# Second norm's rows transposed by DMA, measured first times, and W2 in order of use, in a fused transformer-layer kernel on 8 cores

### What does this kernel compute?

```python
def _latent_layer(x, c, ctx_ak, ctx_av, ctx_bk, ctx_bv, lp):
    ...
    sh1, sc1, g1, sh2, sc2, g2 = _modulation(c, w_mod, b_mod)
    h = _rmsnorm(x, n1) * (1 + sc1) + sh1
    aq, ak, av, bq, bk, bv, ga, gb = _mixer_inputs(h, w_in, qg, kg)
    ...
    a_o = _block_attention(aq, [ctx_ak | ak], [ctx_av | av])       # all 4096 + 512 keys
    b_o = _neighbourhood_attention(bq, bk, bv, ctx_bk, ctx_bv, nat_bias)
    x = x + g1 * _merge(a_o, b_o, ga, gb, w_br_a, w_br_b, w_out)
    h2 = _rmsnorm(x, n2) * (1 + sc2) + sh2                         # the second norm
    return x + g2 * _mlp(h2, w1, w2)                               # w1: 1024x4096, w2: 4096x1024
```

### Which lines change?

The 128 rows of `xm` are no longer transposed by PE into PSUM and modulated on the way out of it by DVE. As soon as they are written, SP issues a DMA transpose from SBUF into their columns of `hm`, and when all four of a tile have landed DVE scales and shifts `hm` in place. The T2 groups drop out of PE's list and out of the PSUM rotation. In the MLP, W2's first quarter is no longer requested last: the quarters are requested in the order 0, 1, 2, 3, and the two tiles of SBUF that hold quarters 0 and 3 change places. The values of the context caches are loaded as whole rows into spare tiles and spread by DVE, where they were loaded in runs of 64 numbers. The model's first times (when weights, context, bias tables and the first rows are taken to be there) are replaced.

```diff
-                self.done[("XL", k)] = end + 20.0
+                self.done[("XL", k)] = 100.0 + 4.0 * (k - 4) if k < 6 else end + (10.0 if k < 8 else 20.0)
...
-            self.done[("WM", x)] = 14.0 + 6.0 * (x // 2)
-        self.done[("WM", 8)] = 90.0
-        self.done[("CTX",)] = 50.0
-        for kind, t in (("BK", 38.0), ("BQ", 44.0), ("VQ", 60.0), ("KV", 60.0)):
+            self.done[("WM", x)] = 21.0 + 7.5 * (x // 2)
+        self.done[("WM", 8)] = 105.0
+        self.done[("CTX",)] = 66.0
+        for kind, t in (("BK", 51.0), ("BQ", 58.0), ("VQ", 84.0), ("KV", 84.0)):
...
-            cost = 1.3
+            cost = 3.0 if x == 0 else 1.3
...
-                self.done[("BIAS", j)] = now + 32.0 + 4.0 * j
+                self.done[("BIAS", j)] = now + 44.0 + 4.0 * j
...
-            if f == 2 and prev is not None:
-                out += [("T2", prev, q) for q in range(2)]
     out += [("O", 7, s) for s in range(4)]
-    out += [("T2", 7, q) for q in range(2)]
...
+        elif kind == "XM":
+            _, m, x = j[0]
+            k = 4 * self.nth[m] + x
+            self.sp(end, "TX", m, x)
+            self.done[("TX", k)] = end + 5.0
+            if x == 3:
+                self.job("dve", ("EM", m), 2.6, [("TX", k)], 1, ("EM", m))
+        elif kind == "EM":
+            self.sp(end, "HS", j[0][1])
...
                     elif kind == "CX":
+                        if x == 0:
+                            e.wait_ge(ctx_ld, 16 * 3)
+                            o = VB[:, 0:4, :, :].rearrange("p t j (e d) -> p (t j) e d", d=64)
+                            v = cwt.rearrange("p (a e d) -> p a e d", e=2, d=64)
+                            e.tensor_copy(out=o[:, :, 0, :], in_=v[:, :, 0, :])
+                            e.tensor_copy(out=o[:, :, 2, :], in_=v[:, :, 1, :])
+                            e.tensor_copy(out=VA[:, 0:4, :].rearrange("p t (e d) -> p t e d", d=64)[:, :, 0:3:2, :],
+                                          in_=cvt.rearrange("p (a e d) -> p a e d", e=2, d=64))
...
-                        for h in range(2):
-                            o = VB[:, 0:4, :, 128 * h:128 * h + 64].rearrange("p t j d -> p (t j) d")
-                            e.dma_start(out=o, in_=vbv[:, :, h, :]).then_inc(ctx_ld, 16)
-                            e.dma_start(out=VA[:, 0:4, 128 * h:128 * h + 64], in_=vav[:, :, h, :]).then_inc(ctx_ld, 16)
+                        e.dma_start(out=cwt[:, :], in_=ctvb[:, :]).then_inc(ctx_ld, 16)
+                        e.dma_start(out=cvt[:, :], in_=ctva[:, :]).then_inc(ctx_ld, 16)
...
-        def turn_xm(e, f, b):
-
-            for q in range(2):
-                for x in range(8):
-                    c, s = 4 * f + 2 * q + x // 4, x % 4
-                    ins = e.transpose(out=bankh(2 * b + q)[:, x * 128:(x + 1) * 128],
-                                      in_=xm[s][:, c * 128:(c + 1) * 128], identity=idb[:, :])
-            ins.then_inc(fill2, 1)
...
-                    for cc in range(4):
-                        c = 4 * q2 + cc
-                        ins = e.tensor_scalar(out=hm[:, c, :], in0=bankh(2 * b + cc // 2)[:, cc % 2 * 512:cc % 2 * 512 + 512],
-                                              scalar1=mods(2, c, v), scalar2=mods(3, c, v), op0=ALU.mult, op1=ALU.add)
-                    ins.then_inc(evict_t, 1)
+                    e.wait_ge(turned, 16 * (4 * n + 4))
+                    for c in range(8):
+                        ins = e.tensor_scalar(out=hm[:, c, :], in0=hm[:, c, :], scalar1=mods(2, c, v), scalar2=mods(3, c, v),
+                                              op0=ALU.mult, op1=ALU.add)
+                    ins.then_inc(hm_ready, 1)
...
                     if n >= 1:
-                        e.wait_ge(fill2, g2idx[("T2", order2[n - 1], 1)] + 1)
+                        e.wait_ge(turned, 16 * (k - 3))
                     e.tensor_scalar(out=xm[s][:, :], in0=x1[k % 2][:, :], scalar1=nw[:, 1, s:s + 1], scalar2=None,
                                     op0=ALU.mult).then_inc(xm_ready, 1)
...
+                elif st[0] == "TX":
+                    m, s = st[1:]
+                    n = nth2[m]
+                    e.wait_ge(xm_ready, 4 * n + s + 1)
+                    if s == 0 and n >= 1:
+                        e.wait_ge(hm_st, 16 * n)
+                    e.dma_start_transpose(out=hm[:, :, s * 128:(s + 1) * 128], in_=xm[s][:, :]).then_inc(turned, 16)
...
+            e.dma_start(out=W2[0][:, :, :], in_=W2d[0, :, :, :]).then_inc(w2_ld[0], 16)
+            e.wait_ge(evict_b, 80)
             e.dma_start(out=W2[1][:, :, :], in_=W2d[1, :, :, :]).then_inc(w2_ld[1], 16)
-            e.wait_ge(evict_b, 80)
+            e.wait_ge(mt_ready, 80)
             e.dma_start(out=W2[2][:, :, :], in_=W2d[2, :, :, :]).then_inc(w2_ld[2], 16)
-            e.wait_ge(mt_ready, 80)
-            e.dma_start(out=W2[3][:, :, :], in_=W2d[3, :, :, :]).then_inc(w2_ld[3], 16)
...
-                    if i == 0 and fp == 4:
-                        e.wait_ge(xm_ready, 40)
-                        for _, g, _, b, was in last_t2:
-                            free2(e, was)
-                            turn_xm(e, g2[g][2], b)
...
             e.wait_ge(fill2, g2idx[("O", 7, 3)] + 1)
-            e.dma_start(out=W2[0][:, :, :], in_=W2d[0, :, :, :]).then_inc(w2_ld[0], 16)
+            e.dma_start(out=W2[3][:, :, :], in_=W2d[3, :, :, :]).then_inc(w2_ld[3], 16)
```

More of the change, by code:

```diff
@@ L519 @@
 ORDER2 = [8, 9, 0, 1, 2, 3, 4, 5, 6, 7]
-PIECES = {"G": 8, "B": 4, "O": 8, "T2": 1}
+PIECES = {"G": 8, "B": 4, "O": 8}
 N_UNIT = 8 * 8 * 18
@@ L568, in after @@
                 self.sp(end + 0.01, "MW", 2)
-            deps = [j[4]] + ([("T2", ORDER2[self.nth[m] - 1], 1)] if self.nth[m] else [])
+            deps = [j[4]] + ([("TX", k - 4)] if k >= 4 else [])
             self.job("dve", ("BN", m, x), 2.4, deps, 1, ("BN", k))
@@ L596, in group_ready @@
             deps = [("HL", n)] + ([("FM", 8 * m + 7)] if m < 8 else [])
-        elif kind == "O":
+        else:
             deps = [("MT", m, 7)]
-        else:
-            deps = [("XM", 4 * n + 3)]
         if any(d not in self.done for d in deps):
@@ L675, in piece_of_merge @@
             self.fill, self.fill_was = got
-        if self.piece == PIECES[kind] // 2 and kind != "T2" and self.half_at + 0.35 > now:
+        if self.piece == PIECES[kind] // 2 and self.half_at + 0.35 > now:
             return False
         self.steps["pe"].append(("f", self.gi, self.piece, self.fill, self.fill_was if self.piece == 0 else None))
-        now += 1.3 if kind == "T2" else 0.444
+        now += 0.444
         self.now = now
@@ L705, in piece_of_merge @@
             self.job("dve", ("EO", self.gi, self.fill), 1.4, deps, 0, ("EO", k), self.fill)
-        else:
-            self.job("dve", ("ET", self.gi, self.fill), 2.2, [ev], 0, ("ET", m, x), self.fill)
         self.gi, self.piece, self.fill = self.gi + 1, 0, None
@@ L888, in build @@
         wm4 = [BTb[:, k * 4096:(k + 1) * 4096].rearrange("p (c n) -> p c n", c=8) for k in range(2)]
-        ckt = hT[1][:, :, :].rearrange("p c n -> p (c n)")[:, 0:2560]
+        flat = hT[1][:, :, :].rearrange("p c n -> p (c n)")
+        ckt, cvt = flat[:, 0:2560], flat[:, 2560:3072]
+        cwt = QTB[1][:, :, :].rearrange("p j n -> p (j n)")
         wm4 += [KTB[:, 2 * k:2 * k + 2, :].rearrange("p j n -> p (j n)").rearrange("p (c n) -> p c n", c=8) for k in range(2)]
@@ L1049, in p1_pe @@
                         elif kind == "CX":
-                            e.wait_ge(ctx_ld, 16 * 5)
+                            e.wait_ge(ctx_ld, 16 * 3)
                         elif kind == "T":
@@ L1367, in p1_pool @@
                     if n == 0:
-                        e.wait_ge(ones_set, 3)
                         e.dma_start(out=ckt[:, :], in_=ctk[:, :]).then_inc(ctx_ld, 16)
-                        vbv = ctvb.rearrange("p (a e d) -> p a e d", e=2, d=64)
-                        vav = ctva.rearrange("p (a e d) -> p a e d", e=2, d=64)
-                        for h in range(2):
-                            o = VB[:, 0:4, :, 128 * h:128 * h + 64].rearrange("p t j d -> p (t j) d")
-                            e.dma_start(out=o, in_=vbv[:, :, h, :]).then_inc(ctx_ld, 16)
-                            e.dma_start(out=VA[:, 0:4, 128 * h:128 * h + 64], in_=vav[:, :, h, :]).then_inc(ctx_ld, 16)
+                        e.dma_start(out=cwt[:, :], in_=ctvb[:, :]).then_inc(ctx_ld, 16)
+                        e.dma_start(out=cvt[:, :], in_=ctva[:, :]).then_inc(ctx_ld, 16)
                         e.dma_start(out=wA[:, :, :], in_=w_a.rearrange("p (c n) -> p c n", c=8)).then_inc(wA_ld, 16)
@@ L1528, in no2 @@
         def no2(kind, m, x):
-            return {"G": 8, "B": 8, "O": 4, "T2": 2}[kind] * nth2[m] + x
+            return {"G": 8, "B": 8, "O": 4}[kind] * nth2[m] + x
         s2 = ExitStack()
@@ L1566, in build @@
         fill2, fill_half, gate2 = sem("fill2"), sem("fill_half"), sem("gate2")
```

(46 more changed lines are left out.)

### What does the profiler show before the change?

One profiled execution on the slowest core, in us unless ns is written; L12 is line 12 of the kernel. 1 busy time (PEld: TensorE's weight loads), 2 busy tenths in 40 slices (PEclk: granted clock), 3 DMA queues, 4 the chain that ended last, 5 costly groups with the idle time before them and its releaser, 6 DMA issues.

```text
span 3450.9 us, 76689 instructions; the slowest of 8 cores (3438.2 to 3450.9 us)
## 1 busy us (share of the span) xinstructions
PE 3224.5 (93%) x27900; PEld 1835.2 (53%) x27900; DVE 1281.4 (37%) x1967; ACT 1914.1 (55%) x2341; POOL 869.4 (25%) x805
## 2 busy tenths in 40 slices
PE   3699999999899999999999999988999999999998
PEld 1344444445344455454454445446676666767675
DVE  2445444446335444353544535441121121212111
ACT  0265555564788999999898899712122222212121
POOL 2444434322012112021220202132222222222222
PEclk8899999999899999999999999999999999999999
DMA  9434324311513134041331414145111111101010
GB/s 163 120 96 93 82 72 90 76 48 71 190 32 93 52 73 99 21 99 42 89 79 42 99 38 93 56 163 174 38 56 37 56 42 51 62 31 62 35 59 25
DMA packets 109058, 258.66 MB, mean 75 GB/s; under 512 B 15520, under 2 KB 56608, under 8 KB 102560
## 3 DMA queue, kind: packets, MB, share of 16 engines
q1 hardware_dynamic: 87216, 207.61, 17.8%
q0 software_dynamic: 21488, 46.14, 9.4%
HBM read 221.19 MB, written 103.83 MB: 94 GB/s over the span
## 4 chain that ended last, share of the span: by engine, by line
PE 83%; ACT 5%; issue 4%; DVE 3%; another core or an unknown queue 2%; DMA 2%; POOL 1%; ACTq 0%; DVEq 0%; POOLq 0%; SPq 0%
PE PS L1625 34%; PE PS L2000 31%; PE PS L967 17%; ACT P L1713 3%; ACT PT L1133 2%; DMA W<-W2d 1%; DMA xt<-xs 1%; PE PS L1078 1%; DVE hT L1187 1%; PE PS L1617 1%; DVE tt L1750 0%; DVE mm L1736 0%; ACT LR L1142 0%; ACT LR L1141 0%
## 5 line engine op out<-in xcount | busy, mean ns | idle before, releaser
L1713 ACT ACTIVATE P<-PS 128x1024 bf16<-128x1024 f32 x1152 | 1132.4, 1028 | 116.0 <-PE PS L1625 87.2
L1625 PE MATMUL PS<-P,VA 64*128 64x512 bf16 x4608 | 677.4, 376 | 2.4 <-ACT P L1713 0.4
L2000 PE MATMUL PS<-W,UT 128*128 128x512 bf16 x2560 | 557.2, 380 | 11.8 <-DMA W<-W2d 11.8
L2000 PE MATMUL PS<-h,W 128*128 128x256 bf16 x5120 | 562.5, 273 | 2.6 <-DVE hm L1762 1.4
L2000 PEld LDWEIGHTS PS<-h,W 128*128 128x128 bf16 x5120 | 500.8, 98 | 65.4 <-issue 3.5
L2056 ACT ACTIVATE rl<-PS 128x512 f32<-128x512 f32 x320 | 190.8, 597 | 561.7 <-PE PS L2000 525.3
L1133 ACT ACTIVATE PT<-PS 128x1024 bf16<-128x1024 f32 (+3 forms) x400 | 330.3, 841 | 252.8 <-PE PS L967 250.4
L1625 PE MATMUL PS<-QT,KTA 64*128 64x512 bf16 x2304 | 451.3, 377 | 13.6 <-ACT P L1713 10.1
L2000 PEld LDWEIGHTS PS<-W,UT 128*128 128x128 bf16 x2560 | 250.7, 98 | 310.8 <-issue 13.9
L1625 PEld LDWEIGHTS PS<-P,VA 64*128 64x128 bf16 x4608 | 257.3, 94 | 210.5 <-issue 26.3
L1625 PE MATMUL PS<-h,wG 64*128 64x512 bf16 x2560 | 361.4, 377 | 5.5 <-DVE mm L1736 3.3
(11 more groups left out here) (145 smaller groups left out, 3655.5 us busy)
## 6 DMA issues: line engine op xcount, KB each, us to landing
X<-x SPq DMA_DIRECT2D x40, 512.0 KB, 5.6
x<-X SPq DMA_DIRECT2D x20, 1024.0 KB, 6.9
xr<-xs SPq DMA_DIRECT2D x32, 512.0 KB, 10.6
ys<-x SPq DMA_DIRECT2D x32, 512.0 KB, 3.4
xt<-xs SPq DMA_DIRECT2D x30, 512.0 KB, 4.6
HT<-hT SPq DMA_DIRECT2D x10, 1024.0 KB, 5.1
h<-HT SPq DMA_DIRECT2D x10, 1024.0 KB, 5.0
HT<-hm SPq DMA_DIRECT2D x10, 1024.0 KB, 4.4
```

Of the source, the lines that this page charges most:

```text
L1625: return e.matmul(out, lhsT=l, rhs=r, start=first, stop=last, skip_group_check=True)
L1713: e.activation(out=P2[u % N_P2][:, :, :].rearrange("p h q -> p (h q)"), in_=pair2(b), func=AF.Exp, scale=0.125).then_inc(exp2, 1)
L2000: return e.matmul(out, lhsT=l, rhs=r, start=first, stop=last, skip_group_check=True)
```

### How fast was the old version?

| | before |
|---|---|
| median of 3 runs | 3455.0 us (3450.84 to 3522.8) |
| the profiled execution's own time | 3452.44 us |
| its span, slowest core | 3450.9 us (others 3438.2 and up) |
| granted PE clock of the cores | 0.983 to 0.986 |
| PE busy | 3224.5 us (93%) |
| ACT busy | 1914.1 us (55%) |
| DVE busy | 1281.4 us (37%) |
| POOL busy | 869.4 us (25%) |
| 0 to 110 us | PE busy 32.7, DMA share 0.98, 174 GB/s |
| 110 to 1000 us | PE busy 804.6, ACT 528.5, DMA share 0.33 |
| 1000 to 2250 us | PE busy 1223.5, ACT 1114.3, DMA share 0.27 |
| 2250 to 2330 us | PE busy 64.1, ACT 10.4, DMA share 0.48 |
| 2330 to 3451 us | PE busy 1099.6, ACT 249.4, DMA share 0.16 |

### What did the forecast say?

The prediction took TensorE (PE) as the limit around the second norm, busy 1223.5 of 1250 us. Gains of 17 + 4 + 5 + 10 + 10 = 46 us, less 6 for exponentials, gave 3455 - 40 = 3415 us, range 3385 to 3448.

### Faster or slower?

The edit hardly moved the run time (-0.38%).

Over nine executions each, the changed kernel's median is 3442.96 us and that of the kernel before 3452.45 us; over the six of each in which all cores ran alike the medians are 3439.5 and 3451.8 us and the ratio is 0.9962 (95% interval 0.9951 to 0.9972). So it is faster by 0.4%, some 13 us. The profiled execution took 3442.96 us.

A forecast was written before the change was run, and what follows sets the result against it.

The forecast's parts named there:

- the terms for the start: Kernel start: PE's 19.1 us wait for an exponential partly goes, whole context rows mean fewer small packets; 10 us for both.
- W2's old wait: MLP: PE waited 11.8 us for the W2 quarter requested last and used first; 10 us counted back.
- off the path: Second norm: DVE trades evictions from PSUM for passes from SBUF to SBUF, claimed not to lengthen the run.
- Transposes off PE in stage 2: Second norm, 1000 to 2250 us: 256 transposes leave PE, and their 17.0 us should come off the end.
- The fear that exponentials would take some of it back: Stage 2: some of the gain turns into PE waits for exponentials, already 13.1 us; 6 us taken off.
- The seam: Seam to the MLP: 64 transposes gone, about 4 us, and 5 of 9.1 us waiting for normalised rows back.
- The way to the other side: SyncE's queue: 40 DMA transposes each hold it 25 us, queries come late, time about 3540 us; no separate chance given.
- The chances: Whole kernel: faster by over 2% 0.10, within 2% 0.84, slower by over 2% 0.06.

### Why was the prediction wrong?

It forecast 3415 us (3385 to 3448), 40 us less than before; the time is 3442.96 us, inside the range, but the gain is 13 us and not 40. That it lies inside says little, as the range reached to within 7 us of the old time. The direction and the terms for the start and for W2's old wait held. What failed is the step that put DVE's new work, scaling rows in SBUF that a DMA has transposed, "off the path": a pass that must wait for a DMA is on the path as soon as something PE needs stands behind it in DVE's list. It cost PE 26.1 us in one wait at the start of the MLP, and 22.1 us in stage 2 on the slowest core, where it had been 3.3 us.

**The main cause of the measured outcome.** The change takes about 15 us off the start, 7 us off stage 2 and 3 us off the seam to the MLP, and gives 8.5 us back in the first tile of the MLP (medians over the cores). There the last tile's DMA transposes come behind requests for 10 MB of weights, one is held 27.2 us at its issue, DVE stands at the modulation of these rows ahead of the MLP's first squaring, and PE waits 26.1 us. With that modulation moved behind the squarings, and nothing else changed, the stretch from the first MLP matmul to the first that reads W2 fell from 57.0 to 28.0 us on the median core. Of these 29 us only 5.1 stayed, as the rest of the MLP grew from 1083.3 to 1107.2 us: W2's last quarter is requested behind the same held transposes, and PE then waited 19.6 us for it. So the price of the DMA transposes at the MLP is not the 26 us but 12.8 us, which is what the MLP gained when they were put back on PE and all else of the change was kept. The stop also let the clock fall to its 1.2 GHz level: the first 21 matmuls behind it took 203 ns each, at a granted clock of 0.52, where the 160 ahead of it took 110 ns each, so 2 us more.

By stage, the 40 us were 10 at the start, 11 in stage 2 (17 less 6), 9 at the seam and 10 at the MLP. The median core shows 15.0, 6.6, 2.7 and a loss of 6.8: 17.5 us. The slowest core, which sets the time, shows 9.5 us in the profiled executions (3450.9 against 3441.4 us), as its stage 2 was 15 us longer than that of the next.

**Point by point.**

- Transposes off PE in stage 2, 17 us foreseen. Stage 2 became 6.6 us shorter on the median core and, on the slowest, 9.9 us longer than on the slowest core before (1323.6 against 1313.7 us). The size fits and was hidden: with the kernel's order model told that a transpose lands after 16 us and not 5, so that DVE has other work first, stage 2 took 1297.2 us, 16.2 us less than before, in one profiled execution. The fear that exponentials would take some of it back (6 us) was not borne out: PE's waits for them in stage 2 were then 10.6 to 11.4 us a core, against 12.9 to 14.2 before.
- The seam, 9 us foreseen (4 of PE time, 5 of waiting). It became 2.7 us. The waits for normalised rows, 9.1 us, went, but PE waits 12.6 us on every core for the last head's output (`AOA`), which DVE's new list has behind two more rounds of norm work. This was read from the timeline and not tested by a run.
- W2 in order of use, 10 us foreseen. The 11.8 us are gone, yet with the DMA transposes the MLP's first tile and the rest take 1140.3 us against 1133.5 before. With the transposes put back on PE and W2's new order kept they take 1127.5 us, 6 less than before, so the term was of the right kind and over half its size; PE still waits 6.1 us for W2 there.
- The start, 10 us foreseen. It gave 15.0 us on the median core and 23.3 us between the two cores that set the times (first exponential at 907.0 and 883.7 us). The 19.1 us wait for one exponential went, and that for the projection weights fell from 17.3 to 4.0 us; waits of 6.8 us for norms and 4.5 us for a modulation weight came. What the new times and what the whole context rows gave of it was not separated.
- The way to the other side, all 40 transposes at 25 us each. The median was 1.44 us to issue; one was at 27 us, where 10 MB of loads were ahead of it, and five in stage 2 were at 5 to 10 us on the slowest core. The fear was set on the average queue, and the place that counted was the one where 10 MB are requested within 5 us. The 3540 us given for it were not added up from anything shown.

The chances (0.84 within 2%) suited the outcome; the sum did not, because beside 6 us for exponentials it had one entry for each thing removed and none for the wait that the new DMA would bring to an in-order list.

### What carries over to other kernels?

When a transfer replaces an engine's own work, look for who waits for it in order, and what stands behind that wait: put the waiting instruction behind all that is more urgent, and give the order model the landing time under load (here 16 us served and 5 did not), not the one on a quiet chip. Then look for the busiest place of its queue: work that is needed late but asked for behind 10 MB of weights stalls both the engine that waits for it and the requests behind it, so that mending one of the two gave back 5.1 us here and not 26; another issuing engine didn't help. No run mends both together with the landing time. A gain taken from PE can be whole and still not be seen; reading stage by stage on all cores shows it where the total doesn't.

### What did the runs show of the hardware?

- A request in many small pieces can be held at its issuing engine while bulk loads are under way. The transposes brought 42,237 more packets, about 1056 each (146,399 against 104,162 with them on PE). Behind 10 MB one was held 27.2 us from SyncE, 21.5 us from ScalarE, and a plain copy of the same bytes in the same columns 26.6 us; behind 4 MB the first two took 13.8 us together. From ScalarE, and as a plain copy, it was the second of the four that was held; the first took 1.6 and 0.7 us. Two stores of whole rows, with the same 10 MB requested just ahead of them, took 2.77 us together. What limit is met there, room in the DMA rings or another, these runs don't show.
- Such a hold differs from core to core and from run to run. In the profiled execution the slowest core had five transposes of 4.8 to 10.4 us in stage 2, and its stage 2 was 15 us longer than the next; on three cores none took over 4 us, and their stage 2 was among the shortest (1304.3 to 1305.5 us).
